# Attention bias and mask as a product with a table of exponentials on VectorE, and five pieces of the down weights fetched in a later stage

**Profile.** How to read it: one execution, slowest core, us unless ns; L and a number is a source line. 1 busy time by engine, 2 the same in 40 slices (tenths; PEclk the granted TensorE clock), 3 DMA queues, 4 the chain that set the end, 5 groups by cost and what they waited for, 6 DMA issues and landing times.

```text
span 1335.4 us, 20282 instructions; the slowest of 8 cores (1329.6 to 1335.4 us)
## 1 busy us (share of the span) xinstructions
PE 1264.3 (95%) x7501; PEld 596.1 (45%) x7501; DVE 535.8 (40%) x980; ACT 421.1 (32%) x739; POOL 198.4 (15%) x394
## 2 busy tenths in 40 slices
PE   2699999999999999899999999999999999899997
PEld 1344444444454444344444444444445444344443
DVE  3136616873565653112342212243155565521122
ACT  3242111433555433112341111233455644211111
POOL 3010102330221121002220000112011211200000
PEclk9999999999999999899999999999999999999999
DMA  9996999856344469773558656202533145997111
GB/s 176 173 203 104 165 174 150 143 103 119 49 88 88 88 110 166 136 158 110 173 142 157 126 98 110 48 1 48 95 49 65 33 86 94 168 158 132 42 48 64
DMA packets 32089, 148.16 MB, mean 111 GB/s; under 512 B 3274, under 2 KB 8567, under 8 KB 20344
## 3 DMA queue, kind: packets, MB, share of 16 engines
q0 software_dynamic: 26128, 129.64, 55.0%
q1 hardware_dynamic: 5864, 17.22, 3.6%
HBM read 258.36 MB, written 8.40 MB: 200 GB/s over the span
## 4 chain that ended last, share of the span: by engine, by line
PE 87%; DMA 8%; DVE 2%; issue 1%; ACT 1%; POOL 1%; ACTq 0%; DVEq 0%; POOLq 0%; another core or an unknown queue 0%
PE psall L592 23%; PE psall L568 16%; PE psall L573 16%; PE psall L703 10%; PE psall L661 7%; DMA RING<-w_gu 6%; PE psall L722 4%; PE psall L750 3%; PE psall L675 2%; DMA R<-w_adat 2%; PE psall L785 2%; PE psall L761 2%; PE psall L545 1%; PE psall L755 1%; ACT R L965 1%
## 5 line engine op out<-in xcount | busy, mean ns | idle before, releaser
L592 PE MATMUL psall<-R 128*128 128x512 bf16 x1408 | 307.5, 379 | 0.0
L568 PE MATMUL psall<-HT,RING 128*128 128x512 bf16 x928 | 222.6, 383 | 11.9 <-DMA RING<-w_gu 10.4
L1098 DVE TENSOR_TENSOR R<-SG,psall 128x512 bf16<-128x512 f32 x136 | 93.4, 687 | 338.3 <-PE psall L573 321.5
L573 PE MATMUL psall<-HT,RING 128*128 128x512 bf16 x928 | 219.8, 380 | 0.0
L592 PEld LDWEIGHTS psall<-R 128*128 128x128 bf16 x1408 | 137.1, 98 | 161.8
L890 ACT ACTIVATE SG<-psall 128x512 f32<-128x512 f32 x136 | 81.2, 597 | 369.8 <-PE psall L568 351.0
L703 PE MATMUL psall<-HT,RING 128*128 128x512 bf16 x640 | 149.0, 382 | 4.8 <-DMA RING<-w_gu 4.4
L568 PEld LDWEIGHTS psall<-HT,RING 128*128 128x128 bf16 x928 | 91.1, 99 | 123.4 <-issue 16.7
L573 PEld LDWEIGHTS psall<-HT,RING 128*128 128x128 bf16 x928 | 91.0, 98 | 110.5 <-issue 1.9
L965 ACT ACTIVATE R<-psall 128x1024 bf16<-128x1024 f32 x101 | 101.5, 1022 | 64.2 <-PE psall L761 42.1
L1115 DVE TENSOR_TENSOR XH<-psall,GG 128x1024 f32<-128x1024 f32 x32 | 39.2, 1225 | 140.0 <-ACT SG L901 139.9
(11 more groups left out here) (141 smaller groups left out, 1072.7 us busy)
## 6 DMA issues: line engine op xcount, KB each, us to landing
RING<-w_gu POOLq DMA_DIRECT2D x53, 1024.0 KB, 9.7
R<-w_down POOLq DMA_DIRECT2D x44, 512.0 KB, 24.3
RING<-w_in POOLq DMA_DIRECT2D x10, 1024.0 KB, 9.7
RING<-w_adat POOLq DMA_DIRECT2D x8, 1024.0 KB, 13.9
out<-X SPq DMA_DIRECT2D x16, 512.0 KB, 2.6
R<-w_adat POOLq DMA_DIRECT2D x6, 1024.0 KB, 16.4
R<-w_gu POOLq DMA_DIRECT2D x5, 1024.0 KB, 71.5
X<-x POOLq DMA_DIRECT2D x8, 512.0 KB, 36.9
```

What stands on the lines that cost most here:

```text
L568: ins = e.matmul(PS[bG][:], lhsT=rb[:, k, jj * 128:(jj + 1) * 128], rhs=HT[:, k, tb * 512:(tb + 1) * 512], start=(k == 0), stop=(k == 7))
L573: ins = e.matmul(PS[bU][:], lhsT=rb[:, k, 256 + jj * 128:256 + (jj + 1) * 128], rhs=HT[:, k, tb * 512:(tb + 1) * 512], start=(k == 0), sto ...
L592: ins = e.matmul(PS[b0 + hh][:], lhsT=AT[:, t // 4, j, (t % 4) * 128:(t % 4 + 1) * 128], rhs=WD[:, j, hh * 512:(hh + 1) * 512], start=(j = ...
L1098: e.tensor_tensor(out=AT[:, tb, g % 11 * 2 + jj, :], in0=SG[:, i % 2, :], in1=PS[(i % 3) * 2 + 1][:], op=ALU.mult).then_inc(*done("mul", h ...
```

**Old kernel.**

- time before, median of 3 runs: 1341.66 us (lowest 1338.84)
- the profiled execution's own time: 1336.98 us
- its span in the profile (slowest core): 1335.4 us (cores 1329.6 to 1335.4)
- TensorE matmul busy: 1264.3 us, 95% of the span
- VectorE busy: 535.8 us, 40%
- ScalarE busy: 421.1 us, 32%
- GpSimd busy: 198.4 us, 15%
- granted TensorE clock: 0.993 to 0.996 on all cores

**Computes.**

```python
def rms_norm(x, g):
    y = x32 * lax.rsqrt(jnp.mean(x32 * x32, axis=-1, keepdims=True) + EPS)
    return y.astype(x.dtype) * g

def swiglu(h, w_gate, w_up, w_down):
    return (jax.nn.silu(h @ w_gate) * (h @ w_up)) @ w_down

def band_attention(q, k_band, v_band, bias, valid, sink):
    s = jnp.einsum('bnqhgd,bnshd->bnhgqs', q, k_band).astype(jnp.float32) * scale
    s = jnp.where(valid[None, :, None, None, None, :], s + bias[None, None], NEG_INF)
    # softmax over s (mixer A: with exp(sink) added to the sum), then @ v_band

def hybrid_mixer(h, ...):
    # A: 8 heads in 2 groups, own chunk + 2 previous, bias = -slope[h] * |t - s|, sinks
    # B: 8 heads, own chunk + 8 previous, bias = rel_bias_b[h, clip(t - s, -128, 128) + 128]
    y = jnp.concatenate([rms_norm(oa, g_grp_a), rms_norm(ob, g_grp_b)], axis=-1)
    return y @ w_out + b_out

def sandwich(x, y_fn, g_pre, g_post, shift, scale, gate, weight):
    h = rms_norm(x, g_pre) * (1.0 + scale[:, None, :]) + shift[:, None, :]
    return x + weight * gate[:, None, :] * rms_norm(y_fn(h), g_post)

# reference(): x = sandwich(swiglu 1, 0.5); x = sandwich(hybrid_mixer, 1.0); x = sandwich(swiglu 2, 0.5)
# SEQ 2048, D_MODEL 1024, D_FF 2816, HEAD_DIM 64, CHUNK 64; one sequence per core
```

**Modification.** The tables now hold exponentials: exp(bias) where a key is visible and 0 where it is not. The two identity matmuls of every pair are gone, and the scores start their PSUM banks. Behind ScalarE's exponential, VectorE multiplies the 128x1024 bf16 buffer with the table, for all pairs of group A and for group B's own block and the one before it (62 pairs of 101). For B's further blocks the bias is one constant per head; the table of B is divided by that constant's exponential, which cancels in the softmax, and only the furthest block (12 pairs) needs a mask, which GpSimd applies by multiplying half of the columns with a column of ones and zeros. ScalarE makes the table of B from a ring tile (`tab`) by 16 exponentials between the first gate/up stage and the first down stage, in place of four VectorE operations in the first mixer. Of the 11 down pieces that were fetched at the end of the mixer, five (6 to 10) are now issued during the gate/up stage behind it, after its groups 10 to 14. The scheduler knows of the new steps, so the orders of all engines in the mixer are made anew.

```diff
-            biasA[:, ko, h, :] = np.where(valid, b, NEGM).astype(np.float32)
-    maskB = np.zeros((128, 4, 128), dtype=np.float32)
-    for ty, koff in enumerate((0, -1, -2, -4)):
-        dchunk = qc - (2 * koff + sc)
-        valid = (dchunk >= 0) & (dchunk <= 8)
-        maskB[:, ty, :] = np.where(valid, 0.0, NEGM).astype(np.float32)
+            biasA[:, ko, h, :] = np.where(valid, np.exp(b), 0.0).astype(np.float32)
     ident = np.eye(128, dtype=np.float32)
-    return biasA * 8.0, maskB * 8.0, ident
+    return biasA, ident
 
 def build_nc(stage=3, dbg=False):
...
-    EB = sb("EB", [128, 4, 8, 128], BF16)
-    MASK = sb("MASK", [128, 512], BF16)
+    EB = sb("EB", [128, 2, 8, 128], BF16)
+    FAR = sb("FAR", [128, 16], F32)
+    SEEN = sb("SEEN", [128, 1], F32)
...
         if hf == 0:
+            add(("tab",))
             for n in range(8):
...
-    TILE_OF = {0: 0, -1: 1, -2: 2, -3: 2, -4: 3}
     LATE_PARTS = 14
+
+    def weighted(kind, ko):
+
+        return kind == "A" or ko >= -1
...
-            for q in range(11):
+            for q in range(6):
                 step("pool", ("wd", q), 0.7, [("pv", n - 1)], 4)
...
-                step("pe", ("score", s), 0.86, need, 2, 2)
+                step("pe", ("score", s), 0.44, need, 2, 2)
                 step("act", ("exp", s), 1.06, [("score", s), ("pv", s - NPT) if s >= NPT else None], 0, 0, ("score", s))
                 need = [("exp", s)]
+                if weighted(kind, ko):
+                    step("dve", ("weigh", s), 0.71, [("exp", s)], 0)
+                    need = [("weigh", s)]
+                elif ko == -4:
+                    step("pool", ("clear", s), 0.6, [("exp", s)], 0)
+                    need = [("clear", s)]
                 if m + ko >= 4:
                     need.append(("evac", "va", (m + ko) // 2 * 2, (m + ko) // 2 * 2 + 1) if kind == "A" else ("evac", "vb", m + ko))
                 if s == first[m] and m:
...
-                w.wait_ge(*at("table", TILE_OF[ko]))
             for r in range(2):
                 claim(banks[r])
-                tab = EA[:, ko + 1, r * 4:(r + 1) * 4, :] if kind == "A" else EB[:, TILE_OF[ko], r * 4:(r + 1) * 4, :]
-                e.matmul(PS[banks[r]][:], lhsT=IDENTB[:], rhs=tab.rearrange("p h q -> p (h q)"), start=True, stop=False)
             ins = None
             if kind == "A":
                 for r in range(2):
                     rows = slice(r * 64, r * 64 + 64)
                     ins = e.matmul(PS[banks[r]][:].rearrange("p (g q) -> p g q", q=128), lhsT=ka[rows, :], rhs=QAT[rows, :, tl],
-                                   start=False, stop=True)
+                                   start=True, stop=True)
             else:
                 for j in range(4):
                     for r in range(2):
                         rows = slice(r * 64, r * 64 + 64)
                         ins = e.matmul(PS[banks[r]][:, j * 128:(j + 1) * 128], lhsT=kb[j][rows, :], rhs=QBT[rows, j, tl],
-                                       start=False, stop=(j == 3))
+                                       start=True, stop=True)
             ins.then_inc(*done("score", hf, s))
             for r in range(2):
                 drained[banks[r]] = [("exp", hf, s)]
                 fresh.update((5, 6, 7))
...
-            w.wait_ge(*at("exp", hf, s))
+            if weighted(kind, ko):
+                w.wait_ge(*at("weigh", hf, s))
+            elif ko == -4:
+                w.wait_ge(*at("clear", hf, s))
+            else:
+                w.wait_ge(*at("exp", hf, s))
...
+            if hf == 0:
+                item = ("tab",)
+                w.wait_ge(*at(*in_ring(item)))
+                w.wait_ge(*at("farneg"))
+                for ty in range(2):
+                    for h in range(8):
+                        c0 = ty * 1024 + h * 128
+                        ins = e.activation(out=EB[:, ty, h, :], in_=RINGF[:, slot_of[item], c0:c0 + 128], func=AF.Exp,
+                                           bias=FAR[:, 8 + h:9 + h], scale=1.0)
+                ins.then_inc(*done("table"))
+                spent[item] = ("table",)
+
...
+        e.memset(SEEN[:], 1.0).then_inc(*done("seen1"))
+        w.wait_ge(*at("seen1"))
+        e.memset(SEEN[0:64, :], 0.0).then_inc(*done("seen"))
+        w.wait_ge(*at("c9"))
+        e.tensor_scalar(out=FAR[:, 8:16], in0=FAR[:, 0:8], scalar1=-1.0, scalar2=None, op0=ALU.mult).then_inc(*done("farneg"))
...
+        def weigh(hf, s):
+            m, kind, ko = PLAN[hf].pairs[s]
+            w.wait_ge(*at("exp", hf, s))
+            if kind == "A":
+                w.wait_ge(*at("tab2"))
+                tab = EA[:, ko + 1, :, :]
+            else:
+                w.wait_ge(*at("table"))
+                w.wait_ge(*at("tabclear"))
+                tab = EB[:, -ko, :, :]
+            e.tensor_tensor(out=PT[s % NPT], in0=PT[s % NPT], in1=tab.rearrange("p h q -> p (h q)"),
+                            op=ALU.mult).then_inc(*done("weigh", hf, s))
...
+            if hf == 0:
+                w.wait_ge(*at("table"))
+                e.memset(EB[64:128, 0, :, 0:64], 0.0).then_inc(*done("tabclear"))
...
-                    if hf == 0 and n in (1, 3, 5, 7):
-                        ty = n // 2
-                        w.wait_ge(*at("tab0"))
-                        w.wait_ge(*at("tab1"))
-                        e.scalar_tensor_tensor(out=EB[:, ty, :, :], in0=EB[:, ty, :, :], scalar=8.0,
-                                               in1=MASK[:, ty * 128:(ty + 1) * 128].unsqueeze(1).broadcast_to([128, 8, 128]),
-                                               op0=ALU.mult, op1=ALU.add).then_inc(*done("table", ty))
...
+                elif kind == "weigh":
+                    weigh(hf, m)
...
-        for i, (dst, src) in enumerate(((MASK[:], maskB_d), (EB[:].rearrange("p a h q -> p (a h q)"), rbT_d),
-                                        (EA[:].rearrange("p a h q -> p (a h q)"), biasA_d))):
-            e.dma_start(out=dst, in_=src).then_inc(*landed("tab%d" % i))
+        e.dma_start(out=EA[:].rearrange("p a h q -> p (a h q)"), in_=biasA_d).then_inc(*landed("tab2"))
+        load()
...
+                elif kind == "clear":
+                    w.wait_ge(*at("exp", hf, m))
+                    w.wait_ge(*at("seen"))
+                    late = PT[m % NPT].rearrange("p (h q) -> p h q", q=128)[:, :, 64:128]
+                    e.tensor_scalar(out=late, in0=late, scalar1=SEEN[:, 0:1], scalar2=None, op0=ALU.mult).then_inc(*done("clear", hf, m))
...
-            gu(hf, 1, {})
+            gu(hf, 1, {NFIRST + 3 + i: 6 + i for i in range(5)})
...
-    rbT = np.zeros((128, 4, 8, 128), dtype=np.float32)
-    for ty, koff in enumerate((0, -1, -2, -4)):
+    rbT = np.zeros((128, 2, 8, 128), dtype=np.float32)
+    for ty, koff in enumerate((0, -1)):
...
```

More of the change, by code:

```diff
@@ L18 @@
 EPS = 1e-6
-NEGM = -30000.0
 class Tally:
@@ L114, in build_nc @@
     sinks_d = din("sinks", [1, 8]).ap()
-    rbT_d = din("rbT", [128, 4096]).ap()
+    rbT_d = din("rbT", [128, 2048]).ap()
+    rbfar_d = din("rb_far", [1, 8]).ap()
     ggrp_d = din("g_grp", [8, 128]).ap()
@@ L118, in build_nc @@
     biasA_d = din("biasA", [128, 2048]).ap()
-    maskB_d = din("maskB", [128, 512]).ap()
     ident_d = din("ident", [128, 128]).ap()
@@ L737, in score @@
                     w.wait_ge(*at("kv0"))
-                w.wait_ge(*at("tab2"))
             else:
@@ L1383, in load @@
                 dst, src = rbuf(slot).rearrange("p k c -> p (k c)"), wadat_d[2 * item[1] + item[2] - 4]
+            elif item[0] == "tab":
+                dst, src = RINGF[:, slot, :], rbT_d
             elif item[0] == "win" and item[2] == 4:
@@ L1520, in sp_program @@
         e.dma_start(out=SINK[:], in_=sinks_d.partition_broadcast(128)).then_inc(*landed("c8"))
+        e.dma_start(out=FAR[:, 0:8], in_=rbfar_d.partition_broadcast(128)).then_inc(*landed("c9"))
         w.wait_ge(*at("blo0"))
@@ L1595, in _prep_inputs @@
     b_in = f(inp["b_in"])[0][perm]
-    biasA, maskB, ident = _const_tables()
+    biasA, ident = _const_tables()
     rb = f(inp["rel_bias_b"])[0]
@@ L1627, in _prep_inputs @@
         "w_in": cols(w_in[:, 0:2048], 512), "w_in4": cols(w_in[:, 2048:2304], 256)[0], "b_qk": np.ascontiguousarray(b_qk), "b_row": np.ascontiguousarray(b_row),
-        "sinks": f(inp["sinks_a"]).reshape(1, 8), "rbT": np.ascontiguousarray(rbT.reshape(128, 4096)), "g_grp": np.ascontiguousarray(g_grp),
+        "sinks": f(inp["sinks_a"]).reshape(1, 8), "rbT": np.ascontiguousarray(rbT.reshape(128, 2048)), "rb_far": np.ascontiguousarray(rb[HORDER, 256].reshape(1, 8)), "g_grp": np.ascontiguousarray(g_grp),
         "w_out": cols(f(inp["w_out"])[0], 512),
         "biasA": np.ascontiguousarray(biasA.reshape(128, 2048)),
-        "maskB": np.ascontiguousarray(maskB.reshape(128, 512)), "ident": ident,
+        "ident": ident,
     }
```

**Outcome.** The edit saved 1.3% of the run time.

The changed kernel took a median of 1321.2 us (1320.82 to 1323.73) against 1340.25 us for the kernel before in the same comparison: a ratio of 0.9871, 95% interval [0.9854, 0.9888], so 1.3% faster. Its profiled execution took 1323.73 us, with a span of 1322.2 us. The forecast was 1303 us. Some executions of every kernel ran with a lower granted clock on one die and took longer; the ratios compare the others only.

What follows compares the result with a forecast made beforehand. The prediction took TensorE to bound both mixers (busy 187.0 of 188 and 174.3 of 179 us). Sum: 1341.7 - 47 (identity matmuls) - 5 (later fetch) + 14 (multiplications' waits) = 1303.7, say 1303 us; range 1285 to 1321 us.

Steps and rivals of the forecast that it cites:

- the outcome within 2%: Whole kernel: the changed kernel's time lies within 2% of the kernel before; chance 0.20, against 0.77 faster and 0.03 slower.
- The identity matmuls are worth 47 us, all of it on the path: Both mixers: removing two identity matmuls for each of 101 key blocks, at 0.47 us a block, gives back 47 us.
- VectorE's multiplications give back 14 us: Both mixers: 62 added multiplications, 0.7 to 0.8 us each, return some gain as TensorE waits, 7 us a mixer.
- the clears lie beside TensorE's work: Mixers: the 12 clears on GpSimd run beside TensorE's work; the sum has no term for them.
- VectorE does not become the pace: Mixers: the strongest slower case had VectorE as pace, 62 multiplications of 1.22 us, about 1366 us; chance of slower 0.03.
- The later fetch of five down pieces gains 5 us: Behind the mixers: fetching five pieces later shortens the queue ahead of the next gate/up tile, cutting TensorE's waits; 5 us credited.
- The table's 16 exponentials lie beside TensorE's work: Making group B's table: its 16 exponentials run beside TensorE's work; the sum has no term for them.

**Why the prediction was right in direction and wrong in size.**

The main cause of the small gain: some 47 us of TensorE work were taken out of the two mixers, but they got only 27 us shorter, because TensorE then waited some 14 us more in them (idle time 4.3 to 12.4 us in the first and 12.5 to 18.8 us in the second, medians of the cores) and part of what it still had to do ran at the 1.2 GHz level of its clock (14.8 us of busy time, 3.1 us before), so that its busy time there fell by 42 us only. Another 8 us were lost in the gate/up stages behind the mixers, where the DMA engines could not deliver in time. Measured: 1340.25 to 1321.2 us, ratio 0.9871 [0.9854, 0.9888]; this is the outcome within 2%, which had a chance of 0.20.

- *The identity matmuls are worth 47 us, all of it on the path.* The size of the work was right and the second half of the sentence failed. It took a TensorE that is busy 99% and 97% of the mixers for the engine that sets their end everywhere. It is that while projections or gate/up blocks can be put between the pairs of a query tile and a key block. In the first mixer the last projection ended 13.9 us sooner than before (98.6 against 112.5 us after the mixer's start), but the first gate/up block, which is bound to the norm and output chain of the first four tiles, started 2.5 us later (118.1 against 115.6 us): 16.4 of the 20 us were lost between these two. That stretch with nothing to put in grew from 3.1 to 19.1 us. In the second mixer it was long before as well (22.0 us, now 18.1 us), and the gate/up block started at 129.4 instead of 139.8 us. Around 400 us TensorE was busy 20.1 of 25 us at a mean clock of 0.80, where it had been busy 24.9 us at 1.00. Without the identity matmuls a pair costs TensorE 0.40 us for the scores and 0.41 us for the value matmuls, 0.81 us, less than ScalarE's 1.02 us for its exponential; at the 1.2 GHz level the two took 0.61 and 0.60 us, 1.21 us, more than that. But a pair took 2.1 us in these stretches (nine exponentials in 19.1 us), and ScalarE was busy only 13.8 of the 19.1 us: they are as long as a chain of waits through several engines, and which link of it counts most stays open.

- *Shown from two sides.* With 40 of the identity matmuls put back in just these stretches, nominally 9.4 us of work, the clock there went back to 1.00, TensorE's busy time grew by 6.4 us and the mixers by 2.4 us: most of TensorE's work there fits into its waits and does not set the length. With half of every exponential left out, and no multiplications, both mixers shrank by 21.7 us in sum against the same kernel with whole exponentials, and the first gate/up block came at 109.2 and 118.9 us instead of 117.6 and 126.5. So the length of the exponential bears on the loss. How much of this is ScalarE's rate, how much the delay that each exponential adds to the chains, how much the clock (18.8 us of matmuls at 1.2 GHz became 1.5 us) and how much the new order, which left 5 and 3 exponentials in these stretches in place of 9 and 10, was not parted.

- *VectorE's multiplications give back 14 us, and the clears lie beside TensorE's work.* The cost of one multiplication was forecast well (0.7 to 0.8 us against 0.69 to 0.71), and VectorE does not become the pace (127 us of 180 in the first mixer). With all multiplications and clears left out the kernel ran at a ratio of 0.9861 [0.9846, 0.9877], 1.3 us better, which is not clear of noise; but a wait of 4.0 us for a gate/up tile then came up in the second mixer, and up to some 5 us of their cost can be hidden behind it. That the clears lie beside TensorE's work failed: one takes 1.6 us or more, and on the slowest core a wait of TensorE ended with one seven times, 5.6 us in sum, against 1.8 us for multiplications. The allowance of 14 us stood for a loss of 20 us (47 less 27) that came for the most part in another way: that it made the forecast better was luck.

- *The later fetch of five down pieces gains 5 us.* Wrong in sign. Alone, on the kernel before, it cost 6 us (ratio 1.0045 [1.0028, 1.0061]); together with the bias change it made no difference that can be told (0.9886 [0.9864, 0.9907] with all 11 pieces fetched where they were). The forecast took the waits at the mixers' ends for the whole price and did not ask whether the DMA engines are free where the pieces go. They are not: the five pieces share the last part of the stage with one gate/up tile after every group, and TensorE waits. In the trace of the changed kernel the DMA share is 0.83 at 1170 to 1180 us, 0.24 in the 10 us behind, and 1.02 and more from 1200 to 1220 us, where TensorE falls to 6.73 of 10 us. The gate/up stages were long with all 11 pieces fetched where they were, too (90.9 and 91.1 us), perhaps because a shorter mixer leaves less time for the same transfers; no run shows that. Issued three groups sooner, the same pieces cost 5.8 us less over the two stages, and the ratio went to 0.9830 [0.9815, 0.9846].

- *The table's 16 exponentials lie beside TensorE's work.* Nearly. The first down stage became 1.0 us longer. The likely cause, which no run tests alone: the ring tile that holds the table is given free only after them, so a tile of the modulation weights is issued later (chain of waits of the changed kernel, in order of time):

```profile
214.62 3.32 ACT EB L1031 x11
...
218.47 14.82 DMA RING<-w_adat
```

  On four of the eight cores, the slowest among them, the first down stage then takes 81.2 to 81.8 us instead of 79.2. The kernel that has only the later fetch keeps 79.2 us on all cores, so it is the bias change that does it.

- *The range, 1285 to 1321 us,* missed by 0.2 us at its upper end. The two larger errors, 6 us for the loss in the mixers (14 forecast, 20 measured) and 13 us for the fetch and the stages behind the mixers (5 credited, 8 lost), were in the same direction: a saving on the busiest engine was counted nearly in full, with no look at the stretches where that engine's filler runs out, and a transfer was moved with no look at the DMA engines.

**What to carry to other kernels.**

An engine that is busy 99% of a stage is only that busy with the filler that its schedule has. Before counting a saving in full, look for the stretch in which no filler can be ready, and ask what chain of engines sets its length. Comparing the per-item cost that is left with the next engine's (here 0.81 us against ScalarE's 1.02 us) tells that the busy engine will wait there, but not how long: an item took 2.1 us. When an experiment shows no difference, look whether a new wait has taken the place of the old one. A transfer that is moved out of one queue's way should be put where the trace shows the DMA engines idle, not only where the buffer is free. And when a change is a bundle, price each part alone: one part here was worth nothing, or less.

**What the runs showed of the hardware.**

- The granted TensorE clock fell to its half level (1.2 instead of 2.4 GHz) without a long pause. Around 400 us the longest gap between matmuls was 1.2 us; TensorE was busy 2.95 of the 5 us from 395 to 400 us, in short pieces, and a mean clock of 0.55 was granted at 400 to 410 us. Scores of 0.40 us took 0.61 us there. Adding 40 matmuls in the two mixers kept the clock at 1.00 in these places, which is likely one reason why they cost 2.4 us and not 9.4.
- GpSimd's clear of 128x512 bf16, on 64 of every 128 columns, took 1.58 us (median of 12), and one of VectorE's operations slows down beside it. An operation that took 0.745 to 0.776 us in all of its runs in the kernel before took 1.12 to 1.19 us the four times that it ran beside a clear (timeline of the changed kernel, one of the four):

```profile
406.06 1.87 POOL L1504 TENSOR_SCALAR R<-R,SEEN 128x512 bf16<-128x512 bf16 x1 [1.92 <-ACT R L971]
406.29 1.18 DVE L1070 TENSOR_SCALAR XH<-X,ST 128x1024 bf16<-128x1024 f32 x1
```

  The Trainium skill ("SBUF — State Buffer", section "Who interferes with whom") says that VectorE's copies and tensor-scalar operations can take a port pair that GpSimd uses too, and that whoever comes second is then blocked until the first instruction ends. This pair of lines agrees in that both are slower, the clear with 1.87 us as well, but not in the block: by these spans VectorE's operation ended at 407.47 us, before the clear at 407.93 us. What it cost the kernel was not parted: without multiplications and clears it ran 1.3 us better.
